# Modulation quarters in pairs in front of the last four down units of a float32 decoder trunk

### Which function is being tuned?

```python
mod = (jax.nn.silu(c) @ w_ada + b_ada).reshape(bsz, N_MOD, 1, D_MODEL)   # N_MOD = 9
sh1, sc1, gt1 = mod[:, 0], mod[:, 1], mod[:, 2]
shm, scm, gtm = mod[:, 3], mod[:, 4], mod[:, 5]
sh2, sc2, gt2 = mod[:, 6], mod[:, 7], mod[:, 8]
x = x + HALF * gt1 * _swiglu(_rmsnorm(x, g_ffn1) * (1 + sc1) + sh1, w_ffn1_up, w_ffn1_down)
hm = _rmsnorm(x, g_mix) * (1 + scm) + shm
# ... the token mixers on hm @ w_in, then W_out: x = x + gtm * mix
x = x + HALF * gt2 * _swiglu(_rmsnorm(x, g_ffn2) * (1 + sc2) + sh2, w_ffn2_up, w_ffn2_down)
# final RMSNorm
```

### What does the change do?

In `ffn(0, 0)` of TensorE's program the eight quarters of sets 3 and 4 are no longer taken one in front of each down unit and one between its tiles, but two in front of each unit:

```diff
--- before.py
+++ after.py
@@ -960,15 +960,15 @@
                 if f:
                     last_down_unit(down + DOWNS - 1, n)
                     return
-                ada_products(3, 0, 1)
-                down_unit(down, n, before + n, lambda: ada_products(3, 1, 2))
-                ada_products(3, 2, 3)
-                down_unit(down + 1, n, before + n, lambda: ada_products(3, 3, 4))
-                ada_products(4, 0, 1)
+                ada_products(3, 0, 2)
+                down_unit(down, n, before + n)
+                ada_products(3, 2, 4)
+                down_unit(down + 1, n, before + n)
+                ada_products(4, 0, 2)
                 ada_turn(3)
-                down_unit(down + 2, n, before + n, lambda: ada_products(4, 1, 2))
-                ada_products(4, 2, 3)
-                down_unit(down + 3, n, before + n, lambda: ada_products(4, 3, 4), 1)
+                down_unit(down + 2, n, before + n)
+                ada_products(4, 2, 4)
+                down_unit(down + 3, n, before + n, norm=1)
```

### What does the profiler show before the change?

One profiled execution on the slowest core, in us unless ns is written; L12 is line 12 of the kernel. 1 busy time (PEld: TensorE's weight loads), 2 busy tenths in 40 slices (PEclk: granted clock), 3 DMA queues, 4 the chain that ended last, 5 costly groups with the idle time before them and its releaser, 6 DMA issues.

```text
span 989.5 us, 20106 instructions
## 1 busy us (share of the span) xinstructions
PE 974.2 (98%) x7567; PEld 937.3 (95%) x7567; DVE 671.2 (68%) x1386; ACT 544.4 (55%) x1015; POOL 618.8 (63%) x535
## 2 busy tenths in 40 slices
PE   9999999999999999999999999999999999999997
PEld 7799999999999998889986898999999999999996
DVE  3777666677666654459996347967666776667676
ACT  5756554566555552364484337665545665545663
POOL 3257766667766564346997133676766776766773
PEclk9999999999999999999999999999999999999998
DMA  9922322223223427746223821223222322223222
GB/s 357 380 90 85 118 94 89 86 94 122 85 86 138 150 97 260 266 159 250 71 50 159 307 73 60 85 94 121 85 86 87 115 99 86 86 89 125 86 86 97
DMA packets 22718, 127.53 MB, mean 129 GB/s; under 512 B 4192, under 2 KB 7392, under 8 KB 8032
## 3 DMA queue, kind: packets, MB, share of 16 engines
q1 hardware_dynamic: 19744, 105.28, 29.8%
q10 hardware_dynamic: 2880, 20.97, 5.6%
HBM read 123.06 MB, written 3.19 MB: 128 GB/s over the span
## 4 chain that ended last, share of the span: by engine, by line
PE 87%; POOL 6%; DVE 2%; DMA 2%; issue 2%; ACT 1%; DVEq 0%; SPq 0%; POOLq 0%; ACTq 0%
PE tile_a L822 23%; PE tile_b L822 23%; PE ada_ps L822 18%; PE tile_a L657 6%; PE tile_b L657 5%; PE tile_a L795 2%; PE ada_ps L633 2%; PE tile_b L795 2%; POOL w_lo L2335 1%; PE tile_b L678 1%; DMA ada_lo<-w_ada 1%; POOL x_hi_room L2533 1%; POOL sums L2488 1%; PE stat_ps L919 1%; POOL v L2533 1%
## 5 line engine op out<-in xcount | busy, mean ns | idle before, releaser
L2377 POOL TENSOR_TENSOR w_lo<-w_raw,w_hi 128x512 fp32r<-128x512 f32 (+1 forms) x177 | 225.5, 1282 | 92.8 <-ACT w_hi L1175 92.8
L2377 POOL TENSOR_TENSOR w_lo<-s_raw,w_hi 128x512 fp32r<-128x512 f32 (+1 forms) x118 | 152.5, 1294 | 74.7 <-ACT w_hi L1175 74.5
L1175 ACT ACTIVATE w_hi<-w_raw 128x512 fp32r<-128x512 f32 (+1 forms) x177 | 109.4, 619 | 65.3 <-PE ada_ps L822 52.6
L822 PE MATMUL tile_a<-x_hi,w_hi 128*128 128x288 f32 x400 | 117.8, 295 | 0.1
L822 PE MATMUL tile_b<-x_hi,w_hi 128*128 128x288 f32 x400 | 117.7, 294 | 0.0
L822 PE MATMUL tile_a<-x_hi,w_lo 128*128 128x288 f32 x400 | 117.7, 294 | 0.0
L822 PE MATMUL tile_b<-x_hi,w_lo 128*128 128x288 f32 x400 | 117.7, 294 | 0.0
L822 PE MATMUL tile_a<-x_lo,w_hi 128*128 128x288 f32 x400 | 117.6, 294 | 0.0
L822 PE MATMUL tile_b<-x_lo,w_hi 128*128 128x288 f32 x400 | 117.6, 294 | 0.0
L2335 POOL TENSOR_TENSOR w_lo<-w_raw,w_hi 128x2048 fp32r<-128x2048 f32 x13 | 59.8, 4603 | 71.6 <-ACT w_hi L1151 67.7
L822 PE MATMUL ada_ps<-x_hi,w_hi 128*128 128x288 f32 x320 | 94.2, 294 | 0.0
(11 more groups left out here) (352 smaller groups left out, 2970.7 us busy)
## 6 DMA issues: line engine op xcount, KB each, us to landing
w_raw<-w_units SPq DMA_DIRECT2D x78, 1024.0 KB, 4.9
ada_lo<-w_ada SPq DMA_DIRECT2D x16, 1024.0 KB, 7.7
ada_lo<-w_ada ACTq DMA_DIRECT2D x14, 1024.0 KB, 7.5
ada_hi<-w_ada ACTq DMA_DIRECT2D x6, 1024.0 KB, 6.3
x<-x_in SPq DMA_DIRECT2D x4, 576.0 KB, 5.5
y_out<-x SPq DMA_DIRECT2D x8, 288.0 KB, 2.5
x_lo_room<-conv_state SPq DMA_DIRECT2D x1, 480.0 KB, 11.1
conv_s_out<-x_lo_room SPq DMA_DIRECT2D x1, 480.0 KB, 4.7
```

The lines of the kernel that those rows point to most:

```text
L822: mm = pe.matmul(ps, slot(w, i)[:, P * k:P * (k + 1)], r, start=(first and n == 0 and k == 0), stop=(n == 2 and k == kc - 1), skip_group_c ...
L1175: nc.scalar.activation(slot(w_hi, i, wide(u)), source, ACT.Copy).then_inc(ready, 1)
L2377: return nc.gpsimd.tensor_tensor(slot(w_lo, i, n), raw, slot(w_hi, i, n).bitcast(F32), ALU.subtract)
```

### What were the times without the change?

| | |
|---|---|
| median of 3 runs | 991.63 us (990.32 to 992.38) |
| the profiled execution's own time | 991.29 us |
| its span in the profile | 989.5 us, 20106 instructions |
| TensorE busy | 974.2 us |
| VectorE, ScalarE, GpSimd busy | 671.2, 544.4, 618.8 us |
| the four down units with their batches | 373.3 to 423 us |

### What was expected?

TensorE, busy 98% of the span, was taken to bound the kernel. Stalls of 4.4, 0.4 and 3.1 less 1.2 for switches make 6.7; with 1.5 for the clock 8.2, so 999.8 us, range 995.5 to 1003.5.

### What happened to the run time?

Run time went up by 1.0%.

| | before | changed |
|---|---|---|
| median | 992.26 us (5 runs, 990.32 to 992.38) | 1002.79 us (5 runs, 999.81 to 1005.14) |
| ratio | | 1.0104, 95% interval 1.009 to 1.0118 |
| span of the profiled execution | 989.5 us | 1001.1 us |

The change makes the kernel slower by 1.04%, 10.3 us by the ratio. The forecast was 999.8 us, 8.2 over the kernel before; the measured median lies 3.0 above it and inside the range.

What follows compares the result with a forecast made beforehand.

Steps and rivals of the forecast that it cites:

- No slack on TensorE, and the end follows: Behind the four down units: TensorE has no slack, so the summed 6.7 us of delay reaches the kernel's end.
- Fewer switches, 1.2: TensorE in the four down units: four merges of batches and of tiles save 1.2 us.
- Quarters 13, 14, 16, 18 free: Batches of these modulation quarters in the down units: their loads land in time, so no wait.
- Quarter 15, 4.4: In front of the second down unit: wanted at 385.9, landing at 390.3, so TensorE stands 4.4 us.
- Quarter 17, 0.4: In front of the third down unit: load lands at 402.3, a stall of 0.4 us, at most 3.2.
- Quarter 19, 3.1: In front of the fourth down unit: load beside a weight unit lands at 417.4, a stall of 3.1 us.
- The clock, 1.5: TensorE's clock falls behind the 4.4 us stall, costing 1.5 us; no fall behind the 3.1 us stall.
- Stalls, and the clock falls twice: Rival, down units: two clock falls add 3.5 to 4.0 us, or quarter 17 lands late; up to 1002.6; chance 0.18.
- the forecast case: Down units: stalls less switches make 6.7 us, plus one clock fall of 1.5; 999.8 us; chance 0.42.
- Not slower: Rival: quarters 15 and 19 load in time, leaving the switches' gain, 990.4 us, or 990.8 with a 0.4 stall; chance 0.04.
- the worst case: Rival of two clock falls or quarter 17 landing late in the down units: up to 1002.6 us; chance 0.18.

Runs made afterwards that it cites:

- e5: Kernel before with only quarters 14 and 15 taken as a pair, in front of the second down unit; ratio 1.0069 to the kernel before.
- e1: Changed kernel with ScalarE's loads also issued in pairs (15 behind 14, 17 behind 16, 19 behind 18, 21 behind 20); ratio 0.9987 to the kernel before.
- e4: Kernel before with only quarters 12 and 13 taken as a pair; ratio 0.9998 to the kernel before.
- e7: Changed kernel with ScalarE's split of the second down unit's weights moved behind the first square and quarter 15's load; ratio 1.0092 to the kernel before.
- e8: Changed kernel with SyncE's load of the fourth down unit's weights held until quarter 15 has landed; ratio 1.0076 to the kernel before.
- e6: Kernel before with only quarters 16 and 17 taken as a pair, in front of the third down unit; ratio 1.0061 to the kernel before.
- e3: Changed kernel with 36 small transposes in front of batch 15 and 24 in front of batch 19, keeping TensorE at work; ratio 1.0057 to the kernel before.
- e2: Changed kernel with only quarter 15's load moved up behind that of quarter 14; ratio 1.0061 to the kernel before.

### Why was the prediction right, and where its size was off?

*No slack on TensorE, and the end follows.* Right. e5 puts a single stall in front of U1, and all of it is in the time.

*Fewer switches, 1.2.* Right: 1.17 from first batch to last tile in e1, 0.35 for the one merge of e4.

*Quarters 13, 14, 16, 18 free.* Right: no wait in front of any of them.

*Quarter 15, 4.4.* Right, to the tenth (longest wait 4.4), and so are its reasons: held by GpSimd's split (e7: 0.21 instead of 1.54 with the split away) and landing late beside other loads (e8: 4.7 instead of 7.6). I had put the lateness down to the weight unit alone. e8 took the three state loads away with it; quarter 19, which has a weight unit and no state load beside it, took 7.7 in the kernel before and 7.2 in the changed one, so a weight unit is enough. Either relief alone cut this stall, to 0.2 and 1.5.

*Quarter 17, 0.4.* Right, 0.3: the load is issued 1.2 behind U1a and lands in 4.8. e6 shows what the same pair costs on the old schedule, 3.9.

*Quarter 19, 3.1.* TensorE waited 2.7 for it: the load landed in 7.2 instead of 7.6. The sum of the three comes out as said: 54.07 less e1's 41.83 is 12.24; less the clock's share it leaves 7.9, and e3, with no clock share, has 8.07. I had 7.9. The waits of 4.4, 0.3 and 2.7 make 7.4 of it; about 0.4 more is that a batch behind a wait takes 1.07 at full clock, where the second of a pair without one takes 0.93 (half of 1.86 in e1), three times. A small misreading on the way: I gave U2a 4.98, which is a tile behind a batch, but behind the turn it takes 4.79 in the kernel before and 4.80 in the changed one. The load of quarter 19 moves with it, so the stall didn't change.

*The clock, 1.5.* This is the term that was mis-sized. The first fall cost what I took: batch 15 and U1a take 1.71 + 5.87 against 1.07 + 5.00, 1.5 us. But I had taken no fall behind quarter 19's stall, calling it near even, and there was one, and a dearer one: 1.93 + 6.89 against 1.07 + 4.98, **2.8 us**. So the clock took 4.3 in all where I had 1.5, and 8.2 + 2.8 is 11.0, against the 11.1 of the trace. By the rule of the Trainium skill that I had set beside it ("TensorE: Matmul & The Clock Gate", section "Loop structure matters more than you think": a burst behind a long DMA wait runs cold) both long stalls had to be followed by slow matmuls. The runs agree with the rule: the seven waits for a load of 2.7 to 6.4 us were all followed by slow matmuls, and those of 0.2 to 1.5 us by none. Its price was a guess on my part, and the runs give it: a fall of the clock cost 1.3 us in e8, 1.5 in the changed kernel's first and in e6, 2.2 in e7, 2.6 in e2, 2.7 in e5 and 2.8 in the changed kernel's second.

*The rivals.* "Stalls, and the clock falls twice" is what happened, with 0.18 of the chance, and not the forecast case with its single fall. "Not slower" lacked what e1 supplies, loads that are issued with their pair. e7 came near its condition, with quarter 15 issued at 381.33 and both 15 and 19 landing as if alone, and was still slower by 0.92%, because quarter 17 then came late.

*The range.* That the median fell inside is in part luck. I wrote that the range leaves out the far end of the worst case, but the worst that I had worked out was 1002.6 and the range went to 1003.5. Closed at 1002.6 it would have missed the median of 1002.79, though not the 1001.9 that 991.63 and the ratio give.

What stays open: why quarter 19's load landed in 7.2 and not 7.6; how much of the slow landings of quarter 17 in e7 and e8 is due to the state loads rather than the weight unit, which was not tried by itself; and what sets the price of a fall of the clock.

### What carries over to other kernels?

Moving a consumer earlier is free only as far as its producer's slack reaches: before grouping work on a full engine, write beside each item when its data lands, and move the loads with it (here: 1.04% slower without that, 0.13% faster with it). When each load waits for a result of the item before, a stall shifts everything behind it, so the prices of several such edits don't add up, and curing one stall can make the next one longer. A stall on TensorE costs more than its length if the clock falls behind it: filling it with idle transposes got back 4.2 of 11.1 us without shortening it.

### What did the runs show of the hardware that was not expected?

- The fall of the clock isn't priced by the stall's length: a wait of 2.7 us (quarter 19, changed kernel) cost 2.8 us, one of 6.4 (e7) 2.2, one of 4.1 (e8) 1.3, and one of 1.5 (e8) left the clock alone. Nor does it always begin at the same place: in e5 the granted clock is 0.85 in 389 to 390 already, before the batch starts at 390.48; in e6 it is still 1.00 in 402 to 403, and 0.50 from 404 on, behind a batch that started at 402.81.
- The same instructions, long before anything that differs, took different times in different executions. The first batch of the four units starts at 373.3 to 373.5 us in the kernel before, e3, e4, e5 and e7, at 374.0 in e6, 374.2 in the changed kernel, 374.8 in e1, 375.2 in e2 and 376.9 in e8. In the changed kernel the granted clock is 0.51 in the window 16 to 18 us, in e8 0.50 in 18 to 22, in the kernel before 1.00 in both. e1 and e2 show it too (0.50 and 0.56 in 16 to 18); e6, late by 0.6, does not. It is one source of scatter between executions, and the reason for comparing distances inside a trace.
- A quarter's landing time depends on its company more than on anything of its own: 4.7 to 5.3 us where no other load was issued in the five us before it, and 7.1 to 8.8 where it was issued within 0.3 us of a weight unit, quarter 17 in e7 aside. The longest were 9.66 (quarter 17 in e7, a weight unit beside it and the state loads 5 to 7 us before) and 10.3 (quarter 17 in e1, 0.8 behind quarter 16 and 2 to 3 behind the state loads), and both are confounded. State loads aren't needed for 8.6: quarter 21 in the kernel before, issued at 417.88 beside a weight unit at 417.84 and over 30 us behind the state loads, took that long.

```profile
ada_lo<-w_ada ACTq DMA_DIRECT2D x1, 1024.0 KB, 8.6
```
